# Tokens normalized tile by tile behind the experts, with the output gate product moved first

### Which function is being tuned?

```python
def rms_norm(x, g): ...          # normalized by the root of the mean square, times g
def first_block(...):
    ...
    x = x + hier_moe(rmsnorm(x, norm_ffn_g), ...)   # 2 of 32 experts for each token
    return rmsnorm(x, norm_final_g)

def mlstm_pool_layer(x, norm_g, w_in, ...):
    u = rms_norm(x, norm_g) @ w_in
    ...
    xm, om, gates, zm, xp, zp = jnp.split(u, [s1, s2, s3, s4, s5], axis=-1)
    xc = jax.nn.silu(causal_conv(xm, conv_w, conv_b))
    ...
    q = jnp.einsum('bshc,hcd->bhsd', xc_h, w_q)      # k likewise, v from xm
    gates = (gates + b_if).astype(jnp.float32)
    ...
    hm = mlstm_chunkwise(q, k, v, i_pre, log_f)
    hm = hm * jax.nn.sigmoid(om)
    ...
```

### Which lines change?

Each tile now has its own two sums of squares, roots, Newton steps, scaling and turns to feature-major; the gain of the second normalization is loaded as a row and multiplied in before the turn. Tiles 1 and 2 are summed on TensorE, in PSUM pairs of their own. The first half of om is made tile by tile between the turns, its second half behind them, and then xm, gates and v2 follow directly. The idle turns on TensorE are gone. The store of the normalized tokens reads another tile, and the expert results are loaded to other places, in the order 0, 1, 2, 3. The diff, cut to its core:

```diff
-TILES2, TILE_ON_PE = (0, 2, 1, 3), 1
+TILES_ON_PE = (1, 2)
+OM_BANKS, TURN_BANKS = ((1, 5, 2, 4), (0, 3, 6, 7)), ((0, 3), (6, 7))
...
-    o += [("hT", 1, j) for j in range(KC)] + [("xm", j) for j in range(KC)]
-    o += [("gates", 0)] + [("om", n, t) for n in range(2) for t in range(TT)]
+    o += [("x2T", h, 0) for h in range(2)]
+    for t in range(TT):
+        o += [("x2T", h, t + 1) for h in range(2) if t + 1 < TT] + [("om", 0, t)]
+    o += [("om", 1, t) for t in range(TT)] + [("xm", j) for j in range(KC)] + [("gates", 0)]
...
+        for n in range(2):
+            add_wide("om", n, cols_of(a_in, D + 512 * n, 512), KC, 512)
         for s in range(4):
             add_slice(("xm", s), cols_of(a_in, 256 * s, 256), KC, 256)
         per_head = lambda w: w.rearrange("h (c p) n -> p (h c) n", p=P)
         add_slice(("gates", 0), t["w_gates"], KC, P)
-        for n in range(2):
-            add_wide("om", n, cols_of(a_in, D + 512 * n, 512), KC, 512)
...
             for e in range(NE):
                 silu(e)
+                if e == NE - 1:
+                    split(slices1, n_slices)
                 y_rows(e)
-            split(slices1, n_slices)
+
+            act.wait_ge(h_turned, NE)
+            split(slices1 + 1, n_slices)
...
+            x2_squares(0)
+            x2g_squares(0)
+            take_root(2, 0)
+            for tt in range(1, TT):
+                x2T_high(tt - 1)
+                x2_squares(tt)
+                x2g_squares(tt)
+                take_root(2, 2 * tt)
+            x2T_high(TT - 1)
+
             for tt in range(TT):
-                copy(x1_tok[:, tt, :], x2g_tok[:, tt, :], r_fin[:, tt:tt + 1]).then_inc(sem("x3_made"), 1)
+                copy(x2g_tok[:, tt, :], x2g_tok[:, tt, :], rstd[:, 2 * tt:2 * tt + 1]).then_inc(sem("x3_made"), 1)
+
+            def om_out(n, tt):
+                src = until_made(act, ("om", n, tt))
+                took(nc.scalar.activation(hm_tok[:, tt, 2 * n:2 * n + 2, :], src[:, :].rearrange("p (h n) -> p h n", h=2),
+                                          ACT.Sigmoid), ("om", n, tt))
+
+            for tt in range(TT):
+                om_out(0, tt)
+            act.wait_ge(sem("half_used"), half_turn[("om", 0, 0)])
+            split(slice_no[("om", 1, 1)], n_slices)
+            split(slice_no[("xm", 0)], n_slices)
+            act.wait_ge(sem("half_used"), half_turn[("om", 1, 0)])
+            split(slice_no[("xm", 1)], n_slices)
+            for tt in range(TT):
+                om_out(1, tt)
...
             split(slice_no[("gates", 0)] + 2, n_slices)
-            split(slice_no[("om", 0, 0)] + 2, n_slices)
             act.wait_ge(sem("g_abs_made"), 1)
             step(nc.scalar.activation(g_e[:, :], g_abs[:, :], ACT.Exp, scale=-1.0))
             nc.scalar.activation(g_l[:, :], g_e[:, :], ACT.Ln, bias=1.0).then_inc(sem("g_log_made"), 1)
...
+            act.wait_ge(x3_stored, 16 * TT)
             copy(v2[:, :, :, MD:], const[:, C_ONE:C_ONE + 2 * TT * MH].rearrange("p (t h n) -> p t h n", t=TT, h=MH))
             for h in range(MH):
                 for tp in range(2):
                     src = until_made(act, ("v2", h, tp))
                     took(copy(v2[:, 2 * tp:2 * tp + 2, h, 0:MD], src[:, :].rearrange("p (t n) -> p t n", t=2)), ("v2", h, tp))
             split(slice_no[("v2", 0)] + 2, n_slices)
+            act.wait_ge(sem("g_m_made"), 1)
+            nc.scalar.activation(g_e[:, :], g_abs[:, :], ACT.Exp, scale=-1.0).then_inc(sem("g_em_made"), 1)
...
-            idle_turns(bank[6], 22)
-            for a in range(2):
-                pe.matmul(bank[3 * a][:, :], ident, x1_tok[:, TILE_ON_PE, a * 512:(a + 1) * 512], start=True, stop=False)
-            pe.wait_ge(sem("w_diag_made"), TOPK)
-            pe.wait_ge(sem(f"y1_loaded{TILE_ON_PE}"), 16)
-            for a in range(2):
-                pe.matmul(bank[3 * a][:, :], w_diag[:, 0, :], y1_tok[:, TILE_ON_PE, a * 512:(a + 1) * 512], start=False, stop=False)
-            pe.wait_ge(sem(f"y2_loaded{TILE_ON_PE}"), 16)
-            for a in range(2):
-                ins = pe.matmul(bank[3 * a][:, :], w_diag[:, 1, :], y2_tok[:, TILE_ON_PE, a * 512:(a + 1) * 512], start=False, stop=True)
-            ins.then_inc(sem("x2_summed"), 1)
-            pe.wait_ge(sem("x2_made"), 2 * TT - 2)
-            idle_turns(bank[6], 24)
-            scaled_turn(1, ("hT", 1), x2n_tok)
+            halves_of = lambda a: slice(a * 512, (a + 1) * 512)
+            for tt in TILES_ON_PE:
+                for a in range(2):
+                    pe.matmul(x2_psum[tt][:, halves_of(a)], ident, x1_tok[:, tt, halves_of(a)], start=True, stop=False)
+            pe.wait_ge(sem("w_diag_made"), TOPK * len(TILES_ON_PE))
+            for k, tt in enumerate(TILES_ON_PE):
+                pe.wait_ge(sem(f"y1_loaded{tt}"), 16)
+                for a in range(2):
+                    pe.matmul(x2_psum[tt][:, halves_of(a)], w_diag[:, k, 0, :], y1_tok[:, tt, halves_of(a)], start=False, stop=False)
+                pe.wait_ge(sem(f"y2_loaded{tt}"), 16)
+                for a in range(2):
+                    ins = pe.matmul(x2_psum[tt][:, halves_of(a)], w_diag[:, k, 1, :], y2_tok[:, tt, halves_of(a)], start=False, stop=True)
+                ins.then_inc(sem("x2_summed"), 1)
+
+            def turn_x2(tt):
+                pe.wait_ge(sem("x2n_made"), tt + 1)
+                for h in range(2):
+                    transposes(("x2T", h, tt), [(x2n_tok[:, tt, (4 * h + c) * P:(4 * h + c + 1) * P], P) for c in range(4)])
+
+            def om_part(tt, b):
+                wh, wl = weights(slice_no[("om", 0, b)])
+                tk = slice(tt * P, (tt + 1) * P)
+                until_taken(pe, ("x2T", b, tt))
+                out = open_bank(pe, ("om", 0, tt)) if b == 0 else bank_of(("om", 0, tt))
+                for c in range(4):
+                    ins = parts3(out[:, :], hT_hi[1][:, 4 * b + c, tk], hT_lo[1][:, 4 * b + c, tk], wh[:, c, :], wl[:, c, :],
+                                 b == 0 and c == 0, b == 1 and c == 3)
+                return ins
+
+            turn_x2(0)
+            for tt in range(TT):
+                ins = om_part(tt, 0)
+                if tt + 1 < TT:
+                    turn_x2(tt + 1)
+                else:
+                    ins.then_inc(sem("half_used"), 1)
+                om_part(tt, 1).then_inc(results, 1)
+            token_wide("om", 1, 512, [(hT_hi[1], hT_lo[1], 0), (hT_hi[1], hT_lo[1], 4)])
             for s in range(4):
-                feature_major("xm", s, lambda j: ("xm", j), hT_hi[1], hT_lo[1], chunk_taken("hT", 1))
+                feature_major("xm", s, lambda j: ("xm", j), hT_hi[1], hT_lo[1])
             narrow(("gates", 0), hT_hi[1], hT_lo[1])
-            for n in range(2):
-                token_wide("om", n, 512, [(hT_hi[1], hT_lo[1], 0), (hT_hi[1], hT_lo[1], 4)])
...
+            def x2_factors(tt):
+                a, b = 2 * tt, 2 * tt + 1
+                dve.wait_ge(ssq_made, before2 + b + 1)
+                step(V.tensor_scalar(var[:, a:a + 1], ssq[:, a:a + 1], 1.0 / D, EPS, ALU.mult, ALU.add))
+                step(V.tensor_scalar(ssum[:, a:a + 1], ssq[:, b:b + 1], 1.0 / D, None, ALU.mult))
+                norms[0] += 1
+                V.scalar_tensor_tensor(out=var[:, b:b + 1], in0=var[:, a:a + 1], scalar=EPS, in1=ssum[:, a:a + 1],
+                                       op0=ALU.mult, op1=ALU.add).then_inc(var_made, 1)
+                newton_steps(2, a)
+                V.scalar_tensor_tensor(out=x2n_tok[:, tt, :], in0=x2g_tok[:, tt, :], scalar=rstd[:, b:b + 1], in1=ga[:, :],
+                                       op0=ALU.mult, op1=ALU.mult).then_inc(sem("x2n_made"), 1)
+
+            def x2T_low(tt):
+                at_ = slice(tt * P, (tt + 1) * P)
+                for h in range(2):
+                    src = until_made(dve, ("x2T", h, tt))
+                    his[0] += 1
+                    dve.wait_ge(hi_made, his[0])
+                    took(V.tensor_tensor(hT_lo[1][:, 4 * h:4 * h + 4, at_], src[:, :].rearrange("p (c n) -> p c n", c=4),
+                                         hT_hi[1][:, 4 * h:4 * h + 4, at_].bitcast(F32), ALU.subtract), ("x2T", h, tt))
+
+            x2_add(0)
+            x2_gained(0)
+            x2_factors(0)
+            x2_gained(1)
+            x2T_low(0)
+            x2_factors(1)
+            x2_gained(2)
+            x2_add(3)
+            x2T_low(1)
+            x2_factors(2)
+            x2_gained(3)
+            x2T_low(2)
+            x2_factors(3)
+            x2T_low(3)
+            split(slices1 + 2, n_slices)
+            dve.wait_ge(sem("half_used"), half_turn[("om", 0, 0)])
+            split(slice_no[("om", 1, 1)], n_slices)
+            split(slice_no[("xm", 0)], n_slices)
+            dve.wait_ge(sem("half_used"), half_turn[("om", 1, 0)])
+            split(slice_no[("xm", 1)], n_slices)
...
             src = until_made(dve, ("gates", 0))
 
             split(slice_no[("gates", 0)] + 2, n_slices)
```

(108 more changed lines are left out.)

12 lines of the change are left out of this document (2 added, 10 removed).

### Where does the old version spend its time?

The page is one execution under the profiler, slowest core; times in us unless marked ns, Lnnn a source line. Parts: engine busy times, 40 slices in busy tenths (PEclk is TensorE's granted clock), DMA queues, the critical chain, the costliest instruction groups (busy, mean ns, idle before and its releaser), DMA issues. The chain is left out here.

```text
span 1813.8 us, 21271 instructions
## 1 busy us (share of the span) xinstructions
PE 1664.5 (92%) x8331; PEld 1212.7 (67%) x8331; DVE 744.8 (41%) x1393; ACT 614.8 (34%) x1072; POOL 136.1 (8%) x201
## 2 busy tenths in 40 slices
PE   6999999999999778888778886899999999999899
PEld 5888888888888733332322322688788888988777
DVE  3544345544565410110100101773546743446782
ACT  4123225444442301111011111645444232457760
POOL 0000001001000011111110110010002000000330
PEclk9999999999999879999998989999999999999999
DMA  7665364653134689999999998432123232322101
GB/s 148 89 102 95 103 93 71 69 68 62 59 120 189 237 331 421 420 420 423 421 423 421 421 421 309 153 105 93 47 70 93 93 141 86 95 71 76 69 2 70
DMA packets 126836, 326.44 MB, mean 180 GB/s; under 512 B 8021, under 2 KB 81493, under 8 KB 118544
## 3 DMA queue, kind: packets, MB, share of 16 engines
q1 hardware_dynamic: 120800, 313.76, 52.6%
q0 software_dynamic: 4928, 8.65, 1.3%
q10 hardware_dynamic: 1008, 2.65, 0.4%
HBM read 318.49 MB, written 14.69 MB: 184 GB/s over the span
## 5 line engine op out<-in xcount | busy, mean ns | idle before, releaser
L1963 DVE TENSOR_TENSOR w_lo<-w_raw,w_hi 128x2048 fp32r<-128x2048 f32 (+1 forms) x72 | 156.8, 2179 | 275.4 <-ACT w_hi L893 267.7
L1700 PE MATMUL bank<-gate,xt 128*64 128x512 f32 x512 | 240.2, 625 | 28.9 <-DMA up<-in_w_e_up 27.6
L893 ACT ACTIVATE w_hi<-w_raw 128x512 fp32r<-128x512 f32 (+3 forms) x138 | 169.7, 1252 | 280.7 <-DMA w_raw<-in_w_in 101.9
L1701 PE MATMUL bank<-up,xt 128*64 128x512 f32 x512 | 240.5, 625 | 0.0
L1700 PEld LDWEIGHTS bank<-gate,xt 128*64 128x64 f32 x512 | 72.4, 144 | 184.4 <-issue 182.6
L2285 DVE TENSOR_TENSOR gated_h<-gu_silu,bank 64x512 f32<-64x512 f32 x32 | 22.1, 690 | 410.8 <-ACT gu_silu L1105 410.8
L1403 PE MATMUL bank<-h1T_hi,w_hi 128*128 128x512 f32 x376 | 151.1, 402 | 0.0
L1723 PE MATMUL bank<-down,hT 128*64 128x512 f32 x256 | 126.9, 642 | 25.7 <-DVE hT L2292 25.7
L1405 PE MATMUL bank<-h1T_hi,w_lo 128*128 128x512 f32 x376 | 147.4, 392 | 0.0
L1404 PE MATMUL bank<-h1T_lo,w_hi 128*128 128x512 f32 x376 | 146.8, 390 | 0.0
L1724 PE MATMUL bank<-down,hT 128*64 128x512 f32 x256 | 126.9, 642 | 0.0
(11 more groups left out here) (682 smaller groups left out, 3619.6 us busy)
## 6 DMA issues: line engine op xcount, KB each, us to landing
gate<-in_w_e_gate SPq DMA_DIRECT2D x32, 2048.0 KB, 31.8
up<-in_w_e_up SPq DMA_DIRECT2D x32, 2048.0 KB, 31.2
down<-in_w_e_down SPq DMA_DIRECT2D x32, 2048.0 KB, 35.2
w_raw<-in_w_in SPq DMA_DIRECT2D x24, 1024.0 KB, 9.4
w_raw<-in_a_w_in SPq DMA_DIRECT2D x20, 1024.0 KB, 5.3
w_raw<-in_w_in SPq DMA_DIRECT2D x16, 512.0 KB, 10.1
w_raw<-in_a_w_out SPq DMA_DIRECT2D x8, 1024.0 KB, 5.0
w_raw<-in_w_conv_out SPq DMA_DIRECT2D x4, 1024.0 KB, 5.3
```

Of the source, the lines that this page charges most:

```text
L893: return nc.scalar.activation(out, in_, ACT.Copy, scale=scale)
L1700: g_ins = pe.matmul(out[0:CAP, :], x, ring_gate[p][:, c, :], start=c == 0, stop=c == KC - 1)
L1701: u_ins = pe.matmul(out[CAP:, :], x, ring_up[p][:, c, :], start=c == 0, stop=c == KC - 1)
L1963: V.tensor_tensor(ring_view(w_lo, n), ring_view(raw, n), ring_view(w_hi, n).bitcast(F32), ALU.subtract)\
```

### How long did it take before?

| What | Value |
|---|---|
| median of 3 runs | 1815.9 us (1814.89 to 1816.62) |
| profiled execution | 1815.65 us, span 1813.8 us |
| TensorE busy | 1664.5 us, 92% of the span |
| VectorE / ScalarE busy | 744.8 us / 614.8 us |
| stretch 1129 to 1160 us | TensorE busy 20.01 of 31.00 us, granted clock 0.83 |
| stretch 1160 to 1172 us, and each stretch of 20 us up to 1272 us | TensorE busy all of it, granted clock 1.00 |
| add of one token tile, of two, on VectorE | 1.28 us |
| multiplication by the gain / square with its sum | 1.23 us / 1.06 us |
| steps from the sums to the second factor (all tiles) | 1151.06 to 1153.03 us |
| pace of products, 128 x 128 by 512 columns | one in 0.227 us |
| first gates product | 1201.86 us, its last 1205.26 us |

### What happened to the run time?

The kernel now needs 0.65% more time.

| | before | changed | ratio, 95% interval |
|---|---|---|---|
| first comparison, 5 runs each | 1816.62 us | 1825.64 us | 1.0065 [1.0054, 1.0076] |
| second comparison, 21 and 6 runs | 1815.20 us | 1826.19 us | 1.0055 [1.0039, 1.0071] |

A forecast was written before the change was run, and what follows sets the result against it. The prediction took TensorE to set the end behind the experts, without idle time from the first xm product to 1272 us. Sum: 1815.9 - 3 + 9 + 1.5 + 2 = 1825.4 us; predicted 1825 us, range 1818 to 1831.

The forecast's parts named there:

- The front: Tiles behind the experts: products begin near 1146 us, not 1158, but VectorE serves tiles in series; gain 3 us of 12.
- The back: From gates into v2: 1.5 us of waiting ahead of v2, 9.0 us for the gates bank, about 2 us lower clock.
- The third term: Behind the wait for the bank of the eighth v2 output: about 2 us, estimated, at the lower clock.
- order term: Gates product directly ahead of v2: loss of 1.5 us and 9 us in waits, plus 2 us at lower clock.
- The strongest way to the other side: Tile rounds overlap, nearly all 12 us gained; gate chain earlier, 5 us of waits: 1809 us; chance of faster 0.10.

### Why was the prediction right in time, and where its steps missed?

The prediction said 1825 us, from 1815.9, with a range of 1818 to 1831; measured were 1825.64 and 1826.19 us. Where it expected the loss, and through which wait, the traces bear it out; some sizes were off, and one term was missing.

**Main cause.** The loss is a bank of PSUM that is freed late. With the output gate moved ahead, the gates product stands directly ahead of v2, and the eighth v2 output has its bank. VectorE frees it with the last step of a chain that ends 24 us behind the end of xm, and TensorE stands still for 8.5 us. With the release moved behind the last reader, and nothing else changed, the kernel took 1817.92 us instead of 1826.19, and the stretch behind the experts (measured from the first load of their results to VectorE's copy of the column factors, which follows the k2 products) 157.0 us instead of 166.2. With 5.3 us more of chain ahead of the release the wait was 13.9 us and the kernel took 1832.47 us.

**The front: right in sum.** The forecast was a gain of 3 us out of the 12 by which the first product starts earlier, since VectorE serves the tiles in series. xm ended 111.1 us behind the load of expert results (1246.45 - 1135.35); before it was 70.7 us, plus 43.6 us of output gate (192 products at 0.227 us) that did not stand ahead of xm then. That is 3.2 us gained. Within it two errors cancel: the first product came 16.6 us behind the load, not 15, and the rounds were shorter, with 4.9 us of waits on TensorE in all, 1.25 us of them ahead of the first product, not about 3 us in each of three. With half of the output gate put back between gates and v2, so that no wait for the chain arises, that stretch took 154.4 us against 156.2.

**The back: right in place, a little short in size.** Forecast were 1.5 us ahead of v2, 9.0 us within it and 2 us of lower clock; the trace has 1.8, 8.5 and, as what is left, 2.9 us. From the end of xm to the copy of the column factors the changed kernel took 1301.56 - 1246.45 = 55.1 us, the kernel before 85.5 us less 43.6 us of output gate, or 41.9: 13.2 us more, of which the two waits are 10.3 (1.8 + 8.5). The third term, an estimate for which the prediction named no row, is the one that was mis-sized: 2.9 us, not 2. Most of it is seen directly: the eighth output's products started 0.21 us apart and the first six of q2 0.43 us apart, against 0.12 and 0.23 at full clock, that is at the lower level, 1.2 GHz. The Trainium skill says the same of such a pattern (TensorE: Matmul & The Clock Gate, section "HAM oscillation"): a wait that is long enough throttles the array again and the next burst starts cold; the trace agrees, with a granted clock of 0.79 and 0.70 in the two stretches of ten microseconds from 1260 us on. From TensorE's timeline, where the eighth output begins at 1270.79 us, q2 begins at 1273.52 us and is back at full clock at 1276.08 us:

```profile
1273.52 0.63 PE L1436 MATMUL bank<-xcT_hi,w_hi 128*128 128x512 f32 x1
1273.94 0.63 PE L1437 MATMUL bank<-xcT_lo,w_hi 128*128 128x512 f32 x1
...
1276.08 0.40 PE L1436 MATMUL x_psum<-xcT_hi,w_hi 128*128 128x512 f32 x1
```

The twelve products of the eighth output took 2.73 us instead of 1.44, and these six 2.56 us instead of 1.36: 2.5 of the 2.9 us.

**What the sum left out.** It ended where the change acts, and took for nothing the row of the second gain: a 4 KB copy that makes it and the load of it. The timed ratios to the kernel before part the outcome: with that copy and load alone 1.0024; with the front tile by tile as well, and half of the output gate put back between gates and v2, 1.0004; with the order as changed, 1.0055 and 1.0065. At 1815 us these are 4.4 us lost with the row, 3.6 us gained by the front, and 9 to 11 us lost by the order. The prediction had 0, 3 and 12.5 us (1.5 + 9 + 2). By these runs its time was met partly by luck, because a term that it lacked stood in for an order term that was somewhat too large.

The parts are less sure than the sum. About half of what the row cost alone, 2.0 us, came behind the experts, where the kernel before puts idle turns on TensorE, and the changed kernel has none. In the traces of the changed kernel the first load of expert results comes 4.2 and 3.8 us later than before, from there to the copy of the column factors 10.0 and 10.2 us are lost, where the prediction had 9.5, and behind that 0.6 and 1.6 us are gained. In the traces the order costs 166.2 - 154.4 = 11.8 us; that the timed runs show up to 2.5 us less lies within the interval of the ratio of 1.0055, 0.0016 or 2.9 us to either side. How the difference of 9 to 12 us divides between row, front and order is not known more closely than this.

**The strongest way to the other side,** rounds that overlap nearly fully and a chain that starts earlier, did not come: the chain began 10.7 us behind the end of xm, as before (1257.15 - 1246.45, against 1217.26 less the 4.7 us that it stood behind another weight split).

### What carries over to other kernels?

An engine that works in order, with banks given out in turn, pays for each output that is freed late, as soon as the products between it and the next user of its bank are taken away: count them before reordering. Free a bank behind its last reader, not behind the last step of the chain that began with it. And when the number of outputs in the turn changes, look at all later outputs too: here four more of them made a stretch of another part of the layer 4.8 us longer.

### What did the hardware show that was not expected?

Idle turns, put in ahead of the tokens' turns in the kernel before, did not keep TensorE's clock up in each execution. In the first trace of the kernel before they ran from 1148.64 for 4.5 us, at a granted clock of 0.66 from 1148 to 1153 us, and the turns of the tokens followed at full clock, 16 in 1.91 us:

```profile
1148.64 4.51 PE L1491 MATMUL bank<-const 128*128 128x128 f32 x24 [3.83 <-DVE x_tok L2376]
1154.76 0.66 PE L1484 MATMUL turned<-const,x2n_tok 128*128 128x128 f32 x4 [1.60 <-DVE x2n_tok L2017]
...
1156.56 1.91 PE L1484 MATMUL bank<-const,x2n_tok 128*128 128x128 f32 x16
```

In the trace of the kernel before with the row of the second gain alone, where this stretch is the same code, they ran at a granted clock of 1.00, took 2.85 us, and the wait behind them grew:

```profile
1150.05 2.85 PE L1497 MATMUL bank<-const 128*128 128x128 f32 x24 [3.83 <-DVE x_tok L2382]
1156.15 1.12 PE L1490 MATMUL turned<-const,x2n_tok 128*128 128x128 f32 x4 [3.27 <-DVE x2n_tok L2023]
...
1159.62 2.98 PE L1490 MATMUL bank<-const,x2n_tok 128*128 128x128 f32 x16
```

TensorE was then idle for 3.27 us, not 1.60, and the 16 turns took 2.98 us, at a granted clock of 0.50 from 1156 to 1160 us: the stretch from the first load of expert results to the copy of the column factors took 158.2 us, not 156.2. Two executions show this, so how often each case comes is not known.

The kernel before with a copy of 4 KB in 4-byte elements and a load of 512 KB put in took 1819.86 us, not 1815.01, and part of that was lost in the attention, 150 us behind the copy and well ahead of the load, where the second half of a weight slice landed in 23.1 us, not 21.6. Whether the copy, or the place in memory that it takes, is the cause was not tried. The Trainium skill (DMA: Bandwidth & Descriptors, section "Specifications") gives 512 B as the least transfer for full rate; no run here shows that this is why, since packets under 512 B only rose from 8021 to 9077 on the page of the profile and the delay showed 150 us behind the copy.
